# Gated linear attention by token tiles: both chunks' state updates in one group, read-outs in the tile's own banks, casts by halves, last norms a step later

## The edit

Both chunks' updates of a tile become one group of eight matmuls that alternate between the two row halves (64 rows each), with the chunks' results in banks 4-5 and 6-7. Tile i has two banks of its own, 0-1 or 2-3 in turn; its values, gates and read-out go there one after the other, then the output projection of the tile before it and the blocks of the last segment. The read-out now begins a step, the updates follow the first gate half, and the output projections come last. Casts go by two heads each. VectorE gates the read-out before the two state updates. The norms of tiles 14 and 15 move from step 2 to step 3, and the tables of the last segment's blocks and of the other norms are laid out anew. At the end of the attention, the first MLP units take other banks.

```diff
-EARLY = {4: [("g", 0)], 5: [("z", 0), ("z", 1)], 6: [("z", 2), ("z", 3)], 7: [("k", 0)], 8: [("k", 1)], 9: [("k", 3)]}
-LATE = {4: [("q", 0)], 5: [("q", 1)], 6: [("q", 2)], 7: [("q", 3)], 8: [("k", 2)]}
...
+EXTRA = {4: [("g", 0), ("q", 0)], 5: [("z", 0), ("z", 1)], 6: [("z", 2), ("z", 3)], 7: [("q", 1), ("k", 0)],
+         8: [("q", 2), ("k", 1)], 9: [("q", 3), ("k", 2)], 10: [("k", 3)]}
+
+NORMS = {1: [12, 13], 3: [14, 15], 4: [NF0, NF0 + 1], 5: [NF0 + 2, NF0 + 3]}
+for _i in range(6, 15):
+    NORMS[_i] = [NF0 + _i - 2]
+
+
+def own(i):
+
+    return (0, 1) if i % 2 == 0 else (2, 3)
+
+
+def extra_bank(what, h):
+    for i, some in EXTRA.items():
+        if (what, h) in some:
+            return own(i + 1)[some.index((what, h))]
...
+                for n in (12, 13):
+                    sp.wait_ge(self.v_sc, n + 1)
+                    ask_x(n + 2)
+            for n in NORMS.get(i, []):
+                turn_xn(n)
...
+        def last_segment(i, n):
+            if n >= len(EXTRA.get(i, [])):
+                return
+            what, h = EXTRA[i][n]
+            b = own(i + 1)[n]
+            pe.wait_ge(self.a_r, 2 * (i + 1) + n + 1)
             if what == "g":
...
-                tok(next_bank(), i, lambda kc: self.WV[:, kc, n * 512:(n + 1) * 512], self.p_v)
+                if i >= 3:
+                    pe.wait_ge(self.v_add, 2 * (i - 3) + n + 1)
+                elif i == 2:
+                    pe.wait_ge(self.v_of, 2 * n + 2)
+                tok(own(i)[n], i, lambda kc: self.WV[:, kc, n * 512:(n + 1) * 512], self.p_v)
...
-        def update(i, e):
-            p = pairs(i)[e]
+            pe.wait_ge(self.a_v, 2 * i + n + 1)
+            tok(own(i)[n], i, lambda kc: self.WR[:, kc, n * 512:(n + 1) * 512], self.p_r)
+
+        def update(i):
+
             if i == 0:
-                pe.wait_ge(self.v_k, 10 + 2 * e)
-            elif e == 0:
+                pe.wait_ge(self.v_k, 12)
+            else:
                 pe.wait_ge(self.v_s, 8 * i)
-            else:
-                pe.wait_ge(self.v_of, 4 * i)
             pe.wait_ge(self.a_v, 2 * i + 2)
             for m in range(4 * (i // 4) + 1, 4 * (i // 4) + 4):
                 pe.wait_ge(*self.kturned(m))
-            part = slice(e * 64, e * 64 + 64)
-            for h in range(HEADS):
-                ins = mm(PS[:, p + h // 2, (h % 2) * 256:(h % 2 + 1) * 256], QK[part, i, 512 + h * 128:512 + (h + 1) * 128],
-                         self.V[part, h * 256:(h + 1) * 256], start=True, stop=True)
-            ins.then_inc(self.p_upd, 1)
-
-        def read(i):
-            p = pairs(i)[0]
-            pe.wait_ge(self.a_cast, 2 * i + 2)
-            pe.wait_ge(self.v_q, 4 * (i // 4) + 4)
             for h in range(HEADS):
                 for e in range(2):
-                    ins = mm(PS[e * 64:(e + 1) * 64, p + h // 2, (h % 2) * 256:(h % 2 + 1) * 256],
+                    part = slice(e * 64, e * 64 + 64)
+                    ins = mm(PS[:, 4 + 2 * e + h // 2, (h % 2) * 256:(h % 2 + 1) * 256],
+                             QK[part, i, 512 + h * 128:512 + (h + 1) * 128], self.V[part, h * 256:(h + 1) * 256],
+                             start=True, stop=True)
+            ins.then_inc(self.p_upd, 1)
+
+        def read(i):
+            pe.wait_ge(self.a_cast, 4 * i + 4)
+            pe.wait_ge(self.v_q, 4 * (i // 4) + 4)
+            for n in range(2):
+                some = EXTRA.get(i - 1, [])
+                if n < len(some):
+                    freed(*some[n])
+                else:
+                    pe.wait_ge(self.a_r, 2 * i + n + 1)
+            for h in range(HEADS):
+                for e in range(2):
+                    ins = mm(PS[e * 64:(e + 1) * 64, own(i)[h // 2], (h % 2) * 256:(h % 2 + 1) * 256],
                              QK[:, i, h * 128 + e * 64:h * 128 + (e + 1) * 64], self.SB[e][:, h, :], start=True, stop=True)
             ins.then_inc(self.p_o, 1)
...
         value(0)
-        update(0, 0)
         gate_out(0, 0)
+        update(0)
         gate_out(0, 1)
-        update(0, 1)
         for i in range(NTT - 1):
+            if i:
+                read(i)
             value(i + 1)
-            for w, h in EARLY.get(i, []):
-                last_segment(w, h)
-            read(i)
+            if not i:
+                read(0)
             gate_out(i + 1, 0)
-            update(i + 1, 0)
+            update(i + 1)
             gate_out(i + 1, 1)
-            for w, h in LATE.get(i, []):
-                last_segment(w, h)
+            last_segment(i, 0)
+            last_segment(i, 1)
             if i >= 1:
-                out(i - 1, 0, next_bank())
-            update(i + 1, 1)
-            if i >= 1:
-                out(i - 1, 1, next_bank())
+                for n in range(2):
+                    pe.wait_ge(self.v_of, 4 * i + 2 * n + 2)
+                    out(i - 1, n, own(i)[n])
         read(15)
...
-        pe.wait_ge(self.a_r, 32)
-        self.pe_unit(0, 0, 4, 0)
+        self.pe_unit(0, 0, 4, 6)
         for n in range(2):
             pe.wait_ge(self.v_add, 27 + n)
-            out(14, n, 2 + n)
+            out(14, n, n)
         pe.wait_ge(self.v_of, 64)
-        self.pe_unit(0, 1, 6, 4)
-        pe.wait_ge(self.v_h, 1)
+        self.pe_unit(0, 1, 2, 4)
         for n in range(2):
+            pe.wait_ge(self.v_add, 29 + n)
             out(15, n, n)
...
-        def cast(c):
-            act.wait_ge(self.v_s, 4 * c + 4)
+            scalar.activation(self.SR[i % 2][:, n * 512:(n + 1) * 512], PS[:, own(i)[n], :], AF.Silu).then_inc(self.a_r, 1)
+
+        def cast(c, n):
+
+            act.wait_ge(self.v_s, 4 * c + 2 * n + 2)
             if c >= 2:
                 act.wait_ge(self.p_o, c // 2)
-            scalar.copy(self.SB[c % 2][:], self.S[:]).then_inc(self.a_cast, 1)
+            hs = slice(2 * n, 2 * n + 2)
+            scalar.copy(self.SB[c % 2][:, hs, :], self.S[:, hs, :]).then_inc(self.a_cast, 1)
...
-        cast(0)
+        cast(0, 0)
+        cast(0, 1)
         gate_out(0, 1)
-        cast(1)
+        cast(1, 0)
+        cast(1, 1)
         for i in range(NTT - 1):
+            if i:
+                squares(i)
             value(i + 1)
-            for w, h in EARLY.get(i, []):
+            if not i:
+                squares(0)
+            for n in NORMS.get(i, [])[:1]:
+                self.act_stat(n, 0, powed=True)
+            gate_out(i + 1, 0)
+            cast(2 * i + 2, 0)
+            gate_out(i + 1, 1)
+            for w, h in EXTRA.get(i, []):
+                if w == "z" and h % 2 == 0:
+                    exps(3, h // 2, (extra_bank("z", h), extra_bank("z", h + 1)))
+            cast(2 * i + 2, 1)
+            cast(2 * i + 3, 0)
+            cast(2 * i + 3, 1)
+            for w, h in EXTRA.get(i, []):
                 if w == "g":
-                    low_rank(3, bank("g", 3, 0))
-            squares(i)
-            for w, h in EARLY.get(i, []):
+                    low_rank(3, extra_bank("g", 0))
                 if w == "z" and h % 2 == 0:
-                    exps(3, h // 2, (bank("z", 3, h), bank("z", 3, h + 1)))
                     logs(3, h // 2)
             if i in (6, 7):
                 decay(3, i - 6)
-            gate_out(i + 1, 0)
-            gate_out(i + 1, 1)
-            if i in (1, 2):
-                self.act_stat(10 + 2 * i, 0, powed=True)
-                self.act_stat(11 + 2 * i, 0, powed=True)
-            cast(2 * i + 2)
-            if i >= 2:
-                self.act_stat(NF0 + i - 2, 0, powed=True)
-            cast(2 * i + 3)
+            for n in NORMS.get(i, [])[1:]:
+                self.act_stat(n, 0, powed=True)
...
-            p = ((4, 6) if i % 2 == 0 else (6, 4))[e]
-            dve.wait_ge(self.p_upd, c + 1)
-            if c >= 1:
-                dve.wait_ge(self.a_cast, c)
+            dve.wait_ge(self.p_upd, i + 1)
             for h in range(HEADS):
-                pu = PS[:, p + h // 2, (h % 2) * 256:(h % 2 + 1) * 256]
+                if c >= 1:
+                    dve.wait_ge(self.a_cast, 2 * (c - 1) + h // 2 + 1)
+                pu = PS[:, 4 + 2 * e + h // 2, (h % 2) * 256:(h % 2 + 1) * 256]
...
         state(0, 0)
-        weight_out(3)
-        weight_out(4)
         state(0, 1)
-        weight_out(5)
-        weight_out(6)
+        for kc in range(3, 7):
+            weight_out(kc)
         for i in range(NTT - 1):
-            for w, h in EARLY.get(i, []):
-                if w == "k":
-                    key(3, h, bank("k", 3, h))
-            state(i + 1, 0)
-            gated(i)
-            for w, h in LATE.get(i, []):
-                if w == "q":
-                    query(3, h, bank("q", 3, h))
-                else:
-                    key(3, h, bank("k", 3, h))
-            if i >= 1:
-                self.dve_add(PH_GLA, i - 1, 0, bank("o", i - 1, 0))
-            state(i + 1, 1)
+            if i in (6, 7):
+                scan(3, i - 6)
             if i == 0:
                 weight_out(7)
```

(135 more changed lines are left out.)

## The program it belongs to

```python
def _gla_mixer(x, w_in, w_gate_up, b_gate, gn, w_out):
    proj = x @ w_in
    q, k, v, r, gl = jnp.split(proj, SPLITS_A, axis=-1)
    log_a = jax.nn.log_sigmoid((gl @ w_gate_up + b_gate).astype(jnp.float32)) / GATE_NORMALIZER
    ...
    cum = jnp.cumsum(log_a, axis=2)
    tot = cum[:, :, -1]
    k_dec = k * jnp.exp(tot[:, :, None] - cum)
    upd = jnp.einsum('bnlhk,bnlhv->nbhkv', k_dec, v)
    ...
    def step(state, inp):
        q_c, d_c, u_c = inp
        state = d_c[..., None] * state + u_c
        return state, jnp.einsum('blhk,bhkv->blhv', q_c, state)
    ...
    o = o * lax.rsqrt(jnp.mean(o * o, axis=-1, keepdims=True) + RMS_EPS)
    o = o.reshape(bsz, seq, VALUE_DIM) * gn.astype(jnp.float32) * jax.nn.silu(r.astype(jnp.float32))
    return o.astype(x.dtype) @ w_out
...
    for i in range(DEPTH):
        j = i // N_MIXERS
        if i % N_MIXERS == 0:
            h = _rmsnorm(x, a_norm[j])
            x = x + _gla_mixer(h, a_w_in[j], a_w_gate_up[j], a_b_gate[j], a_gn[j], a_w_out[j])
        else:
            h = _rmsnorm(x, b_norm[j])
            x = x + _short_conv_mixer(h, b_w_in[j], b_conv[j], b_w_out[j])
        h = _rmsnorm(x, f_norm[i])
        x = x + _conv_ffn(h, f_w_up[i], f_conv[i], f_w_down[i])
    return _rmsnorm(x, final_norm)
```

## Where the time went without the edit

| | us |
|---|---|
| median of 3 runs | 1444.42 (1444.4 to 1444.95) |
| the profiled execution, its time | 1448.86 |
| its span on the slowest core | 1447.5 |
| TensorE busy (matmuls) | 1411.2 (97%) |
| VectorE busy | 822.2 (57%) |
| ScalarE busy | 606.3 (42%) |
| GpSimd busy | 130.8 (9%) |
| chain that ended last | TensorE 94%, ScalarE 2%, DMA 1%, VectorE 1% |

### Profiler output for the unedited kernel

The page is one execution under the profiler, slowest core; times in us unless marked ns, Lnnn a source line. Parts: engine busy times, 40 slices in busy tenths (PEclk is TensorE's granted clock), DMA queues, the critical chain, the costliest instruction groups (busy, mean ns, idle before and its releaser), DMA issues.

```text
span 1447.5 us, 19222 instructions; the slowest of 8 cores (1441.1 to 1447.5 us)
## 1 busy us (share of the span) xinstructions
PE 1411.2 (97%) x6557; PEld 638.1 (44%) x6690; DVE 822.2 (57%) x1041; ACT 606.3 (42%) x1017; POOL 130.8 (9%) x224
## 2 busy tenths in 40 slices
PE   8998999999999999999999999999999999999998
PEld 3433444444444444444444444444444444444443
DVE  5755565655553455445585555675554355545567
ACT  6645675545420443044454333345441044204454
POOL 5211111210100010001000001000100001000100
PEclk9999999999999999999999999999999999999999
DMA  9965235535330321232265333266113112311214
GB/s 230 185 150 102 45 74 76 95 71 87 59 59 1 45 51 25 35 44 51 27 105 88 44 44 59 37 102 110 32 27 59 21 25 51 59 17 28 51 55 178
DMA packets 136705, 97.89 MB, mean 68 GB/s; under 512 B 83089, under 2 KB 120225, under 8 KB 136610
## 3 DMA queue, kind: packets, MB, share of 16 engines
q0 software_dynamic: 50768, 57.76, 24.1%
q1 hardware_dynamic: 85840, 38.90, 12.9%
q10 hardware_dynamic: 2, 0.00, 0.0%
HBM read 117.69 MB, written 8.39 MB: 87 GB/s over the span
## 4 chain that ended last, share of the span: by engine, by line
PE 94%; ACT 2%; issue 1%; DMA 1%; DVE 1%; SPq 0%; DVEq 0%; ACTq 0%
PE PS L856 42%; PE PS L879 21%; PE PS L900 11%; PE PS L732 6%; PE PS L913 4%; PE PS L778 3%; PE PS L627 3%; DMA X<-x 1%; PE PS L760 1%; PE PS L636 1%; PE PS L617 1%; PE PS L770 1%; DVE gl_s L1312 0%; ACT gl_sb L1043 0%; PE PS L623 0%
## 5 line engine op out<-in xcount | busy, mean ns | idle before, releaser
L856 PE MATMUL PS<-xn,wring 128*128 128x512 bf16 x2758 | 606.0, 379 | 3.1
L856 PEld LDWEIGHTS PS<-xn,wring 128*128 128x128 bf16 x2816 | 275.5, 98 | 332.3 <-issue 0.3
L879 PE MATMUL PS<-wring,hh 128*128 128x512 bf16 x1380 | 303.4, 379 | 1.5
L1215 DVE TENSOR_TENSOR X<-X,PS 128x512 f32<-128x512 f32 x256 | 173.6, 685 | 139.1 <-PE PS L879 116.7
L1148 ACT ACTIVATE ffn_ga<-PS,vecs_sb 128x1024 f32<-128x1024 f32 x88 | 97.9, 1112 | 272.4 <-PE PS L856 272.2
L879 PEld LDWEIGHTS PS<-wring,hh 128*128 128x128 bf16 x1408 | 137.8, 98 | 166.1
L1157 ACT ACTIVATE ffn_ga<-ffn_ga 128x1024 f32<-128x1024 f32 x88 | 92.9, 1056 | 248.4 <-DVE ffn_ga L1456 248.4
L1460 DVE TENSOR_TENSOR hh<-ffn_ga,PS 128x1024 bf16<-128x1024 f32 x88 | 107.5, 1221 | 117.9 <-ACT ffn_ga L1157 117.9
L900 PE MATMUL PS<-xn,wring 128*128 128x512 bf16 x753 | 165.1, 379 | 0.8
L1453 DVE SCALAR_TENSOR_TENSOR ffn_ga<-ffn_ga,vecs_sb 128x1024 f32<-128x1024 f32 x88 | 113.0, 1285 | 76.0 <-ACT ffn_ga L1155 71.4
L1456 DVE SCALAR_TENSOR_TENSOR ffn_ga<-ffn_ga,vecs_sb 128x1024 f32<-128x1024 f32 x88 | 113.1, 1285 | 11.0 <-DVE ffn_ga L1453 2.3
(11 more groups left out here) (102 smaller groups left out, 868.5 us busy)
## 6 DMA issues: line engine op xcount, KB each, us to landing
wring<-f_w_up POOLq DMA_DIRECT2D x14, 1024.0 KB, 12.5
wring<-f_w_down POOLq DMA_DIRECT2D x44, 256.0 KB, 7.5
X<-x SPq DMA_DIRECT2D x16, 512.0 KB, 5.5
out<-X SPq DMA_DIRECT2D x16, 512.0 KB, 2.6
wring<-f_w_up POOLq DMA_DIRECT2D x8, 768.0 KB, 9.7
wring<-b_w_in POOLq DMA_DIRECT2D x12, 512.0 KB, 8.8
wring<-a_w_in POOLq DMA_DIRECT2D x8, 512.0 KB, 27.5
X<-x POOLq DMA_DIRECT2D x8, 512.0 KB, 20.8
```

Of the source, the lines that this page charges most:

```text
L856: ins = mm(self.PS[:, b0 + t, :], w[:, kc, jb * 128:(jb + 1) * 128], self.XN[:, kc, c:c + 512], start=(kc == 0), stop=(kc == KC - 1))
L879: ins = mm(self.PS[:, PB[k % 8], :], self.H[:, c, i * 128:(i + 1) * 128], self.row(("d", layer, t, c))[:, n * 512:(n + 1) * 512], start=(c ...
L1215: self.nc.vector.tensor_tensor(xs, xs, self.PS[:, b, :], ALU.add).then_inc(self.v_add, 1)
```

## A guess before measuring

The prediction took TensorE as the limit where the change acts. Its terms, -8.5 - 8.1 - 1.3 + 4.5 = -13.4 us, gave 1431 us, between 1425.5 and 1438.

## Timing with the edit

New time over old: 0.9964, so close to no change.

The changed kernel took 1440.02 us (median of 9 runs) against 1444.86 us for the kernel before (9 runs). The ratio is 0.9964 with a 95% interval of 0.9955 to 0.9973, so 5.2 us less (4 to 6.5), where 13.4 us less had been forecast. Disturbed runs are left out of the ratio, which so differs a little from that of the medians.

What follows compares the result with a forecast made beforehand.

Steps and rivals of the forecast that it cites:

- updates in one group, 16 tiles: Update matmuls of each tile: alternating row halves run at the same time, 16 x 0.53 us saved, -8.5 us.
- stall for reloaded x tiles: Step 2, norms 14 and 15 ahead of state casts: 5.3 us wait and 2.8 us half clock go, -8.1 us.
- wait before the last read-out: TensorE's other wait on a cast: goes too, since both updates come earlier, -1.3 us.
- step 0 without out-projections: Step 0 offers 5 us against a 10.5 us chain: 5 us of waiting, partly replacing older gaps, +2.5 us.
- second gate blocks of steps 5 and 6: Two steps in which the second gate block waits for a Silu, +2 us.
- without a gap: Ordinary token-tile step: TensorE's matmuls follow each other without a gap, so what leaves its queue leaves the time.
- ordinary steps just cover the new chain: Ordinary steps: about 11.9 us each, just covering the 10.5 us from read-out through gated output and states to last cast.

## Review

### Why the prediction was wrong: the long stall was one core's, and two new waits were priced too low

**What set the outcome.** 13.4 us less had been forecast and 5.2 us were measured. The largest part of the difference is the stall in step 2 that the norms of two reloaded tiles cause: it was priced at 8.1 us and is worth about 2. By the rows of core 4 the change removes about 15.6 us from the attention and gives back about 8.7 us in new waits and slow clock in steps 1, 5 and 6. On core 4, from the start of the first value matmuls to the first MLP unit, the kernel took 218.4 us before and 212.5 us after, 5.9 us less. The terms there:

| term | forecast us | found on core 4, us |
|---|---|---|
| updates in one group, 16 tiles | -8.5 | -12.2 (16 x 0.76, a plain step) |
| stall for reloaded x tiles | -8.1 | -2.1 |
| wait before the last read-out | -1.3 | -1.3 |
| step 0 without out-projections | +2.5 | +4.4 |
| second gate blocks of steps 5 and 6 | +2 | +4.3 |
| sum | -13.4 | -6.9 |

About 1 us lies between the sum and the 5.9 us. Some 0.6 us of it is in the first row: five steps that carry blocks of the last segment save less than a plain one, 0.64 us in one that has the same blocks in both kernels (15.77 us before, 15.13 after). The rest isn't assigned.

**The step that failed: the stall.** The prediction took 5.3 us of waiting for a cast and 2.8 us of half clock from the timeline, 8.1 us in all. Both were there, but on core 0 of one execution, and that execution took 1448.86 us where the median was 1444.42. On the other seven cores the same wait was 1.6 to 2.9 us, and six of them kept the full clock. ScalarE waited 5.96 us for the two tiles on core 0 and 2.2 to 3.6 us on the seven. With the move of the norms alone, put into the kernel before, the time fell by 1.9 us (ratio 0.9987, 0.9977 to 0.9996) and the wait was gone from all cores. So the mechanism was right, but the term was mis-sized: 8.1 us forecast, 1.9 us measured (0.6 to 3.3), four times too large; the table of times gave the hint, a profiled execution 4.4 us above the median.

**Step 0, right in kind, too small in size.** The prediction expected 5 us of waiting, because the chain from read-out to cast is 10.5 us and step 0 has 5 us of matmuls, and 2.5 us net. The chain was 12.6 us in the slowest core's trace: gated output began 5.7 us after the read-out instead of 4.8, behind the last output weights, which waited for their loads, and the states stopped for half-casts in between. The wait was 6.8 to 7.8 us, and the matmuls after it ran partly at 1.2 GHz (the granted clock of ten microseconds was 0.68). On core 4 wait and clock came to 9.1 us after (6.76 + 0.44 + 1.9) and 4.7 us before (0.93 + 0.30 + 1.78 + 1.7). With the values of tile 2 put back ahead of that read-out the kernel took 3.3 us less than the change (0.9941 of before), at a clock of 1.00 on five cores and 0.83 to 0.87 on three: the order of step 1 alone costs about that (with both intervals, some 1 to 6 us).

**The gate blocks, also too small.** The prediction gave them 2 us. On core 4 their waits and those of the read-outs and gates behind them sum to 5.6 us, against 1.3 us before. They could not be bought back by order: with the Silu ahead of the half-cast the block's wait fell from 2.38 to 0.52 us, the next read-out's grew from 1.20 to 2.56 us, and the time stayed (0.9971). The Silu is only the place where the wait shows. By the rows ScalarE's chain of half-cast, table load (1.28 us), exponentials and casts sets these steps; no run took a piece out of that chain to show it.

**The updates, right in mechanism, and larger.** The prediction took 0.53 us a tile from two row halves at work at the same time. That they are is shown: with all eight matmuls on one half the group took 0.98 us instead of 0.55, and the kernel lost 5.5 us. That they alternate, as the prediction had it, made no difference: four of one half and then four of the other took the same 0.55 us and the same time (0.9965). The gain was 0.76 us a plain step because the second group of a tile had cost more than its four matmuls. On the core and in the execution that the prediction read:

```profile
256.80 1.89 PE L778 MATMUL PS<-hh,gl_ot 128*128 128x512 bf16 x8
257.02 1.65 DVE L1323 SCALAR_TENSOR_TENSOR gl_of<-PS,ffn_ga,gl_sr 128x256 bf16<-128x256 f32 x4
258.82 0.59 PE L760 MATMUL PS<-gl_v,X 64*128 64x256 bf16 x4
```

```profile
155.53 1.89 PE L778 MATMUL PS<-hh,gl_ot 128*128 128x512 bf16 x8
157.35 0.61 PE L760 MATMUL PS<-gl_v,X 64*128 64x256 bf16 x4
```

The second group starts 2.02 us after eight output matmuls in the first case and 1.82 us in the second, while full-height matmuls follow such eight after 1.74 us (259.34 to 261.08 in the first timeline). In the plain steps, on all eight cores, it starts 0.14 to 0.15 us after VectorE has ended the gating (257.02 + 1.65 = 258.67): its bank held the read-out, and the program before makes it wait for the gated heads (`v_of`). In the steps with blocks of the last segment the gating had long ended, and 1.82 us are left. So the ordinary step, which the prediction took to be without a gap, held a wait of 0.12 to 0.2 us for VectorE, and an entry into a group of 64 rows costs 0.08 us besides; the merged group saves both. No run takes the two apart. The Trainium skill, "TensorEngine Tiling (Array Packing)", section Tiling Modes, says that a change of tiling mode drains the TensorE; the 0.08 us in this trace fit that.

**What the forecast had right.** The sign, the wait before the last read-out, that ordinary steps just cover the new chain (11.68 us from read-out to read-out on core 4 without a wait), and where the new waits would appear.

**The parts don't add up one by one.** With the norms put back in step 2 of the changed kernel all of its gain was gone (1.0000, 0.9991 to 1.0009), though the same move alone gives 1.9 us to the kernel before. In the new order the chain to the read-out has almost no slack: two norms of 1.05 us ahead of the casts made a wait of 2.75 us and a clock of 0.83 on core 4, and no core waited for a reloaded tile.

### What to carry to other kernels

Before a wait in a trace is counted as a gain, read it on every core and hold the profiled execution's time against the median: a stall of the slowest core in one execution is worth only what the other cores share of it. When a step is reordered so that a chain begins and ends in it, price the chain for the first step, which has less work to cover it, from its own rows, and add the slow clock behind the wait (here 1.9 us behind a wait of 6.8). A wait that an order on one engine seems to cause is only worth removing if that engine isn't full up to the next wait: look at what the next reader waits for. And a step without a visible gap can still hold a short wait: compare the distance of starts where the producer ended early with the distance where it ended late.

### What the runs showed of the hardware that was not expected

Matmuls with 64 rows on the two row halves overlapped even when all four of one half preceded all four of the other in the program: 0.55 us for eight in either order, 0.98 us for eight on one half. A group of four 64-row matmuls of 256 columns (0.52 to 0.54 us) thus cost as much as eight on both halves. A change from full height into such a group cost 0.08 to 0.09 us besides (1.82 or 1.83 us from the start of eight full-height matmuls to the group, against 1.74 us to more of the same).
